# Key projections between the turns of the scan operators, and a first expert split into two visits, in a hybrid attention, S5 and mixture-of-experts block

## The edit

Two edits, and a buffer moved. The k projections of tiles 0 and 1 are issued behind the third and the fourth group of operator turns, ahead of `chunk_inputs`, instead of behind it. In the order of visits, rank 31 is visited, then the smallest rank but one, then rank 31 again, then rank 0; before it was rank 31, that small rank, rank 0. One visit is added in all (41 to 42); the slots of the later experts shift, and with them the place of the residual rows for the last sums.

```diff
@@ visit_order
     small = list(range(len(SPLIT), E - FIXED))[::-1]
     final = small.pop(0)
-    order = [E - 1]
+    order = [E - 1, small.pop(0), E - 1]
     for big, parts in enumerate(SPLIT):
         for i in range(parts):
-            if i or big == 0:
+            if i:
                 order.append(small.pop(0))
             order.append(big)
@@
-assert all(SLOT[E * CPE - 1 - i] not in (16, 17) for i in range(CPE))
+assert all(SLOT[E * CPE - 1 - i] not in (2, 3) for i in range(CPE))
@@
-        fx1 = at("final_x1", 96, [P, NT, D])
+        fx1 = at("final_x1", 64, [P, NT, D])
@@ TensorE
             proj(Q_SLOT, 2, 3, bank[QB[3]])
             qk_tr(1)
-            for n in range(8, 16):
-                in_turn(n)
+            for t in range(2):
+                for n in range(8 + 4 * t, 12 + 4 * t):
+                    in_turn(n)
+                pe.wait_ge(s["q_ev"], t + 1)
+                proj(K_SLOT, 2, t, bank[QB[t]])
             pe.wait_ge(s["u_loaded"], 16 + 16 * STEPS)
             pe.wait_ge(s["in_done"], DG // 4)
             for n in range(4):
                 chunk_inputs(n)
             qk_tr(2)
             for n in range(4, 8):
                 chunk_inputs(n)
             qk_tr(3)
-            for t in range(NT):
+            for t in range(2, NT):
                 pe.wait_ge(s["q_ev"], t + 1)
                 proj(K_SLOT, 2, t, bank[QB[t]])
             qk_tr(4)
```

## What the kernel has to compute

```python
mod = silu(c) @ ada_w + ada_b
h = rms_norm(x, norm1_w) * (1.0 + sc1) + sh1
q, k, v, u = split(h @ w_in)
a_out = diff_attention(q, k, v, ...)          # q and k normed per head, rotary on 8 of 32 dimensions
s_out = s5_mixer(u, ...)                      # 2 directions x 32 groups x 64 complex states, scanned over 512 rows
x = x + g1 * (concat([a_out, s_out]) @ w_out)
h2 = rms_norm(x, norm2_w) * (1.0 + sc2) + sh2
logits = h2 @ router_w + router_b             # top 4 of 32, softmax over the 4
for each expert e, on its rows:
    z = rows @ mlp1_w[e] + mlp1_b[e]          # 1024 -> 2048
    act = glu * sigmoid(1.702 * glu) * (lin + 1)
    ys = act @ mlp2_w[e] + mlp2_b[e]          # 1024 -> 1024
x = x + g2 * sum of the 4 gated ys
```

## Where the time went without the edit

| what | value |
|---|---|
| time, median of 3 runs | 1538.32 us (1536.62 to 1540.86) |
| the profiled execution | 1532.81 us, span 1531.1 us |
| TensorE matmul busy | 1381.9 us, 90% of the span |
| DMA, mean over the span | 322 GB/s, 493.45 MB |
| the chain that ended last | PE 60%, DMA 20%, DVE 8%, SyncE's queue 7%, ACT 3% |
| matmuls of `up_part` (L2020) | 595.8 us busy, 10.7 us idle before them |
| matmuls of `chunk_mm` (L2002) | 279.5 + 49.7 us busy, 25.6 + 13.2 us idle before them, ended by DMA of weights |

### One profiled run, no edit

The page is one execution under the profiler, slowest core; times in us unless marked ns, Lnnn a source line. Parts: engine busy times, 40 slices in busy tenths (PEclk is TensorE's granted clock), DMA queues, the critical chain, the costliest instruction groups (busy, mean ns, idle before and its releaser), DMA issues.

```text
span 1531.1 us, 45583 instructions
## 1 busy us (share of the span) xinstructions
PE 1381.9 (90%) x18649; PEld 776.6 (51%) x18649; DVE 526.9 (34%) x1333; ACT 302.2 (20%) x840; POOL 450.4 (29%) x653
## 2 busy tenths in 40 slices
PE   2899999999969999999999889698999989899990
PEld 1446555456445545555555445254545545455550
DVE  3798546763384212222222112121212112122225
ACT  4223256562221101111111011010101111111110
POOL 4056998906501211221121112021111111121120
PEclk9899999999978999999999999699999999999995
DMA  9642145756467799999999999999999999999977
GB/s 251 231 55 56 55 97 166 236 171 196 177 260 299 319 391 377 377 415 415 412 415 395 417 416 374 415 415 415 388 414 394 415 417 415 416 414 416 415 295 275
DMA packets 108753, 493.45 MB, mean 322 GB/s; under 512 B 18032, under 2 KB 22432, under 8 KB 72064
## 3 DMA queue, kind: packets, MB, share of 16 engines
q1 hardware_dynamic: 98336, 468.55, 79.2%
q0 software_dynamic: 8416, 16.98, 3.0%
q10 hardware_dynamic: 1888, 6.30, 1.2%
HBM read 474.18 MB, written 17.84 MB: 321 GB/s over the span
## 4 chain that ended last, share of the span: by engine, by line
PE 60%; DMA 20%; DVE 8%; SPq 7%; ACT 3%; issue 1%; ACTq 0%; DVEq 0%; POOLq 0%
PE bank L2020 25%; PE bank L2002 14%; DMA w_split<-mlp_w 10%; DMA w_ring<-mlp_w 6%; SPq L521 5%; PE bank L1847 4%; PE bank L1678 4%; SPq L524 3%; PE bank L1773 2%; PE bank L2038 2%; PE bank L1995 2%; DMA x_all<-x 1%; DVE in_ops L1085 1%; DMA ada_half<-ada_w 1%; PE bank L1782 1%
## 5 line engine op out<-in xcount | busy, mean ns | idle before, releaser
L2020 PE MATMUL bank<-w_ring,xs_T 128*32 128x256 f32 x10240 | 595.8, 387 | 10.7 <-DMA w_ring<-mlp_w 10.5
L2020 PEld LDWEIGHTS bank<-w_ring,xs_T 128*32 128x32 f32 x10240 | 331.2, 112 | 237.0 <-DMA w_ring<-mlp_w 17.5
L2002 PE MATMUL bank<-w_ring,act_T 128*32 128x256 f32 x4416 | 279.5, 388 | 25.6 <-DMA w_ring<-mlp_w 25.6
L1551 DVE TENSOR_SCALAR glu<-bank 128x128 f32<-128x128 f32 x160 | 46.7, 292 | 461.3 <-PE bank L2020 461.3
L2002 PEld LDWEIGHTS bank<-w_ring,act_T 128*32 128x32 f32 x4416 | 127.5, 110 | 117.6 <-issue 21.6
L1060 ACT ACTIVATE bank<-glu 128x128 f32<-128x128 f32 x160 | 44.5, 278 | 719.3 <-DVE glu L1551 719.3
L803 POOL DMA_INDIRECT ys_rows<-y_rows_sb,row_idx x80 | 82.6, 1032 | 304.8 <-DVE y_rows_sb L1085 300.2
L795 POOL COPY row_idx<-row_table 128x1 int32 x80 | 16.4, 205 | 461.6 <-PE bank L1989 448.8
L1085 DVE TENSOR_TENSOR y_rows_sb<-bank,gate_quarters 128x256 f32<-128x256 f32 x80 | 34.0, 425 | 341.7 <-PE bank L2002 341.7
L781 POOL DMA_INDIRECT xs<-h_rows,row_idx x82 | 85.8, 1046 | 85.9 <-POOL row_idx L795 53.0
L1678 PE MATMUL bank<-dense_ring,h_T 128*128 128x512 f32 x192 | 83.3, 593 | 0.7 <-ACT kpad L900 0.7
(11 more groups left out here) (389 smaller groups left out, 1393.9 us busy)
## 6 DMA issues: line engine op xcount, KB each, us to landing
w_ring<-mlp_w SPq DMA_DIRECT2D x368, 1024.0 KB, 20.8
ada_half<-ada_w SPq DMA_DIRECT2D x16, 1024.0 KB, 5.3
w_split<-mlp_w SPq DMA_DIRECT2D x32, 512.0 KB, 20.0
dense_ring<-w_in SPq DMA_DIRECT2D x4, 2048.0 KB, 9.8
dense_ring<-ada_w SPq DMA_DIRECT2D x3, 2048.0 KB, 30.4
final_rows<-ys_rows SPq DMA_DIRECT2D x4, 1024.0 KB, 13.2
final_rows<-ys_rows SPq DMA_DIRECT2D x2, 2048.0 KB, 14.7
ada_slab<-ada_w SPq DMA_DIRECT2D x1, 2048.0 KB, 39.8
```

The source lines that it names most:

```text
L2002: last = mm(bk[BLK * j:BLK * j + BLK, 0:ZW], x(h0 + i), w_half(SLOT[n], i)[:, ZW * j:ZW * j + ZW], start=False, stop=(stop and i == 1))
L2020: last = mm(bank[q][BLK * j:BLK * j + BLK, 0:ZW], x_part(k), w_half(SLOT[n], q)[:, ZW * j:ZW * j + ZW], start=False, stop=(k == KT - 1))
```

## On the chip

The edit saved 1.2% of the run time.

| | median, us | runs | lowest to highest |
|---|---|---|---|
| before | 1537.93 | 4 | 1536.62 to 1540.86 |
| with the change | 1516.2 | 4 | 1513.74 to 1519.3 |

The ratio is 0.9876, with a 95% interval of 0.983 to 0.9922: 21.7 us faster in the medians. The profiled execution took 1514.2 us (span 1512.5 us), against 1532.81 us (span 1531.1 us) for the profiled one of before.

The account below looks back on a forecast made before the run. The prediction took TensorE to set the expert stage's pace from 462 us until the largest expert's first visit. It summed 1538.3 - 6.6 (expert) - 1.5 (early) = 1530.2 us, so 1530.5 us; range 1525 to 1537 us.

Parts of the forecast that it names:

- both terms of the sum: Expert stage, minus 6.6 us at the largest expert's first two blocks; early stage, minus 1.5 us at the key projections.
- The early term: Early stage: key projections fill idle times, 2.5 us at most; with scan inputs and key normalisation delayed, 1.5 us counted.
- The expert term: Largest expert's first two blocks: waits for late weights and half clock should go, minus 6.6 us.
- the shift lasts: Expert stage: slots free 12 us earlier; next stretch held back by slots, not DMA, so the shift lasts to the end.
- The feared slower case: Expert stage: second expert's last chunks late, half clock returns 6.6 us; GpSimd's delay costs 3 us: 1541 us; slower 0.04.

## Review

### Why the prediction was too small

The change made the kernel 21.7 us faster in the medians (1537.93 to 1516.2 us; ratio 0.9876, 0.983 to 0.9922); 1530.5 us, within 1525 to 1537 us, had been forecast. The direction was right and both terms of the sum exist. The largest part was in neither.

**Main cause: a fall of TensorE's clock that most executions of the kernel before have, as far as their times tell, and its profiled one has not.** The forecast took its early terms from one profile, in which the stretch from 119 to 141 us (turns of the scan operators, two waits on ScalarE, 128 small input products) ran at a granted clock of 1.00. In other executions with the projections in the old place the clock falls to 0.50, its lower level of 1.2 GHz, as the input products begin, behind those waits, and stays there until the large key projections run. One program, with nothing changed ahead of the experts, showed both: its input products took 14.9 us in an execution of 1523.8 us and 26.9 us in one of 1541.2 us, and from the first query projection to the end of the value projections it needed 117.5 and 130.1 us. With the scan delayed alone that stretch was 132.0 us, against 117.6 us in the profile of before. So the fall costs 12.5 to 14.5 us. With the key projections in front of the input products they ran at 1.00 in all three traces (14.8 us), and none of 18 executions with them there took over 1530 us, while of 44 runs of the kernel before in two sets 31 took 1534 us or more (the long ones) and 13 took 1520 to 1532 us (the short ones). That the untraced long runs have this fall is inferred from their times and from their mean granted clock (mostly 0.941 to 0.952, against 0.951 to 0.962 for the short ones); of the traced executions the three of 1541 to 1543 us all have it, and the five of 1514 to 1533 us have not.

**The step that failed** is the base of the sum. It took terms read from a profiled execution of 1532.81 us off a timed median of 1538.3 us, and so put at nothing what the clock does in the stretch of turns, waits and input products in the timed runs. The runs showed 12.5 to 14.5 us there, more than both terms of the forecast together.

The Trainium skill, "TensorE: Matmul & The Clock Gate", section "The HAM clock gate", says that the monitor behind the clock runs free of the kernel, so that the point where the clock changes varies from run to run. The two traces of one program fit it in so far as the same 128 products met a fall in one (26.9 us) and none in the other (14.9 us); that the monitor's phase decides this, no run here shows.

**What in the move does it.** Not mainly the later scan: with GpSimd made to start its scan later and nothing else changed, the kernel took 1536.14 us (ratio 0.9981, 0.9941 to 1.0021). Not the delay of the input products either: with both projections ahead of the turns the products were as late as in the change, but still behind turns and a wait, and the kernel took 1537.88 us against 1539.76 us for before beside it, its trace at 0.50 through the products. With both projections directly in front of the products, and the wait between the turns left in place, it took 1522.9 us (ratio 0.99, 0.9843 to 0.9957). So what counts is what stands directly in front of the products: products behind a wait and turns fall in many executions, products behind a projection in none seen. Whether the projection keeps the clock up, or the wait that is no longer there had let it fall, was not separated, nor whether the waits or the turns matter more.

**The size of 21.7 us is in part luck of the draw.** All four timed runs of before were long ones, and 13 of its 44 later runs were not. With the projections moved alone the runs took 1522.4 us in the mean: 17.1 us less than the 13 long runs of before in the same set (mean 1539.5 us), but 4.7 us less than the 8 short ones (mean 1527.1 us). On an execution without the fall the moved projections gain little more than the waits they fill.

**The early term: 1.5 us forecast, 3.1 us measured.** The filled waits were sized at 2.5 us at most and then cut, because GpSimd's copy of the scaled inputs was expected to end at 167.5 us and hold TensorE back. At the same clock the stretch from the first query projection to the end of the value projections shrank from 117.5 to 114.4 us. The cut was the mistake: the copy ended at 163.15 us and TensorE began the output operators at 164.62 us without waiting. GpSimd's steps ran faster than the old rows: its first copy of 64 elements took 0.24 us instead of 1.04 us, and VectorE was idle beside it, whereas before VectorE was working on the output operators until 145.65 us. The idle times noted in the rows were too small as well: from the start of the third group of turns to the start of the products before took 6.59 us (119.15 to 125.74 us), and the two groups without waits take 3.49 us, 3.1 us less.

**The expert term: 6.6 us forecast, 4.8 us on average in the traces.** The mechanism is as described: the second expert's slots come free earlier, the DMA engines go on at 416 GB/s where they had dropped to 38, and the largest expert's first blocks no longer wait for weights and run at half clock. From the second to the eighth block the three traces with the new order take 70.9 us each; the five with the old order take 74.6 to 77.5 us, 75.7 us on average. The kernel before happened to be the worst of the five. The forecast that the shift lasts held: from the eighth to the eightieth block it is 924.1 to 926.3 us in either order. In the times the gain is smaller, if it is there. The runs with the new order of visits alone give a ratio of 1.0011, 0.9979 to 1.0044, that is 3.2 us faster at best; ten of the 12 were long ones, against 13 of 21 of the kernel before beside them, and the two groups lie 12 us apart in their means. Long against long it is 1537.4 against 1539.5 us, short against short 1524.8 against 1527.1 us (two runs against eight), about 2 us. With the projections moved, the new order on top goes from 1521.56 to 1516.2 us, 5.4 us, measured against the same kernel before in different sets, with intervals that overlap. Its size in time stays less certain than its size in the traces.

**The feared slower case did not occur.** It had the second expert's last chunks come late. From 465 to 560 us TensorE waited for no weights after the change.

**The sum as it should have been**, for a long execution of before: 3.1 us for the filled waits, 12.5 to 14.5 us for the clock, 2 us (by the runs) to 4.8 us (by the traces) for the visits, 17.6 to 22.4 us in all; 21.7 us was measured. The two profiles differ by 18.6 us, nearly as much, but for other reasons, since that of before had no fall: 3.2 us in the early stage, 6.6 us in the first expert blocks, and 8.8 us elsewhere, of which 6.1 us lie between the value projections and the expert blocks (257.3 against 251.2 us). That last stretch took 255.4 to 259.1 us in the three traces with the scan at its old time and 251.2 to 256.9 us in the five with a later scan, 3.7 us less on average. Two traces of one program differ by as much, so a small gain of the later scan there is neither shown nor excluded.

One hint was on the table: the profiled execution of before took 1532.81 us, less than any of its timed runs (1536.62 us and more). A range built on that profile should have asked what the timed runs do that the profiled one does not.

### What to carry to other kernels

When the profiled execution is shorter than every timed run, price the change from a typical run: look for a stretch of waits and small matmuls where TensorE's clock could be at the other level, and work the stretch out at both. A large projection put directly in front of such small matmuls, in place of a wait, can be worth more than the waits it fills: here 3.1 us of waits, and 12.5 to 14.5 us of clock in the executions that fell. Judge a change of 5 us only against executions of the same clock, by the lengths of its own stretch in several traces, since the medians mixed two groups 12 us and more apart.

### What the runs showed of the hardware

- One program ran the same work at both levels of the clock. Behind waits of 0.64 and 1.39 us between groups of matmuls, the granted clock fell to 0.50 and stayed there through 128 products of 128x64 that followed one another without a wait (12.55 and 13.76 us, second trace of the kernel with the new order of visits alone). It was back at 1.00 in the stretch from 155 us, after the 128x512 projections had begun at 152.97 us. Behind waits of 1.07 and 1.38 us, in its first trace, it stayed at 1.00 (7.33 and 7.26 us). So the length of the waits did not tell which of the two would happen.
- GpSimd's copy of 64 elements per partition took 1.04 us while VectorE worked on two SBUF tensors (trace of before), and 0.24 us while VectorE was idle (trace after the change). The Trainium skill, "GPSIMD Engine Reference", section "Specifications", names this contention for VectorE's instructions with two SBUF inputs; the two traces agree.
